# A two-layer-pair model on one Trainium2 core: sums, spreads and scans rearranged around the recurrent layer

### Which function is being tuned?

```python
# state-space layer: decay between tokens of a chunk, one row of sums per head
a_cs = jnp.cumsum(a, axis=-1)
decay = jnp.exp(jnp.where(causal, a_cs[..., :, None] - a_cs[..., None, :], -jnp.inf))
# convolution layer: a norm over 512 channels of each token
mu = jnp.mean(xf, axis=-1, keepdims=True)
var = jnp.mean(jnp.square(xf - mu), axis=-1, keepdims=True)
# recurrent layer, eight heads: gates, their running sums, the scan, a norm per head
log_f = jnp.log(lb + (1.0 - lb) * jax.nn.sigmoid(f_raw))
bc = jnp.cumsum(to_chunks(log_f, HG_DK), axis=3)
o = o * lax.rsqrt(jnp.mean(o * o, axis=-1, keepdims=True) + EPS)
o = (o * gn_g).reshape(B, T, D_HG) * jax.nn.silu(g)
return o @ w_out
```

### Which lines change?

- `spread` uses all 128 rows of `acs_hl` in one product, and the picking matrix holds 0.5 instead of 1, since each part now comes twice.
- Convolution layer: VectorE adds the first three tap sums into `sqsum`, and the mean takes two products, one on `sqsum` and one on the last tile. The variance likewise: VectorE adds the first three squares, and two products are left. ScalarE's third and fourth square wait for VectorE's first addition instead of TensorE.
- `head_sum` of heads 0 to 6: ScalarE copies the squares to fp32r (`sq_high`, in the place of `sqsum`), VectorE writes what is left (`head_square_low`, in slot 3 behind `query_product`, into the place of the squares), and TensorE sums the two parts with ones in fp32r. It waits for the low part where it waited for the square.
- The scans of the last pair move from slot 12 of round 3 to slot 14 of round 3 and slot 1 of round 4.
- Last head: `last_value` multiplies by weight and gate before the root is there and by the root afterwards, and `head_sum(7)`, still in fp32, stands one piece earlier.

```diff
-            dve.memset(ones[:, :], 1.0)
+            step(dve.memset(ones[:, :], 1.0))
+            after()
+            step(dve.tensor_copy(ones_r[:, :], ones[:, :]))
...
-                    rows = slice(h % 2 * 2 * SH, (h % 2 + 1) * 2 * SH)
-                    pe.matmul(mp[h % 2][:, :], pick[rows, hd:hd + 1].to_broadcast([2 * SH, P]), acs_hl[rows, :],
+                    pe.matmul(mp[h % 2][:, :], pick[:, hd:hd + 1].to_broadcast([P, P]), acs_hl[:, :],
                               start=True, stop=True).then_inc(bc_ready, 1)
...
+                pe.wait_ge(acc_added, 1)
+                pe.matmul(mp[0][:, :], ones[:, :], sqsum[:, :], start=True, stop=False)
+                pe.wait_ge(conv_ready, 4)
+                pe.matmul(mp[0][:, :], ones[:, :], acc[:, 3, :], start=False, stop=True).then_inc(mean_ready, 1)
...
                 run(gran, 3)
+                pe.wait_ge(lsq_added, 2)
+                pe.matmul(mp[1][:, :], ones[:, :], sqsum[:, :], start=True, stop=False)
+                pe.wait_ge(lsq_ready, 4)
+                pe.matmul(mp[1][:, :], ones[:, :], sq[:, 1, :], start=False, stop=True).then_inc(var_ready, 1)
...
                 def head_sum(n):
+                    if n == HH - 1:
+                        pe.wait_ge(hsq_ready, n + 1)
+                    else:
+                        pe.wait_ge(hsq_split, n + 1)
...
+                    pe.matmul(mp[2][:, :], ones_r[:, :], sq_high[:, :], start=True, stop=False)
+                    pe.matmul(mp[2][:, :], ones_r[:, :], sq_low[:, n % 2, :], start=False,
+                              stop=True).then_inc(hsum_ready, 1)
...
                 output(HH - 1)
-                run(gran_out, 2)
+                run(gran_out, 1)
                 head_sum(HH - 1)
...
                     act.activation(sq[:, n % 2, :], mp[3][:, :], ACT.Square).then_inc(hsq_ready, 1)
+                    act.activation(sq_high[:, :], sq[:, n % 2, :], ACT.Copy).then_inc(hsq_high, 1)
...
+                dve.wait_ge(lsq_ready, 2)
+                dve.tensor_tensor(sqsum[:, :], sq[:, 0, :], sq[:, 1, :], ALU.add).then_inc(lsq_added, 1)
+                dve.wait_ge(lsq_ready, 3)
+                dve.wait_ge(lsq_added, 1)
+                dve.tensor_tensor(sqsum[:, :], sqsum[:, :], sq[:, 0, :], ALU.add).then_inc(lsq_added, 1)
...
+                def head_square_low(n):
+                    dve.wait_ge(hsq_high, n + 1)
+                    dve.tensor_tensor(sq_low[:, n % 2, :], sq[:, n % 2, :], sq_high[:, :].bitcast(F32),
+                                      ALU.subtract).then_inc(hsq_split, 1)
...
+                def last_value():
+                    n = HH - 1
+                    dve.wait_ge(hsq_ready, n + 1)
+                    dve.wait_ge(hgate_ready, n + 1)
+                    v = value_slot(split0["hg"] + n)
+                    dve.scalar_tensor_tensor(v, mp[3][:, :], prm[:, P_GN + n:P_GN + n + 1], hg[:, n % 3, :], ALU.mult,
+                                             ALU.mult).then_inc(hscaled, 1)
+                    dve.wait_ge(hscaled, n + 1)
+                    dve.wait_ge(hrstd_ready, n + 1)
+                    dve.tensor_tensor(v, v, root[:, :], ALU.mult).then_inc(value_ready, 1)
...
                             elif s == 3:
                                 query_product(n)
+                                if n:
+                                    head_square_low(n - 1)
                             elif s == 4 and n:
                                 head_value(n - 1)
-                                if p == late_pair and k == 12:
-                                    scan(p, 0)
-                                    scan(p, 1)
...
+                            if p == late_pair and k == 14:
+                                scan(late_pair, 0)
+                            elif p > late_pair and k == 1:
+                                scan(late_pair, 1)
```

More of the change, by code:

```diff
@@ L271, in build @@
         ones = sb("ones", [P, P])
+        ones_r = sb("ones_r", [P, P], F32R)
         prm = sb("prm", [P, 4 * P])
@@ L280, in build @@
         wl = sb("wl", [P, HALVES, HALF], F32R)
+        sq_at = nc.sbuf_base() if callable(nc.sbuf_base) else nc.sbuf_base
         sq = sb("sq", [P, 2, L])
@@ L284, in build @@
         rstd = sb("rstd", [P, L])
+        sqsum_at = nc.sbuf_base() if callable(nc.sbuf_base) else nc.sbuf_base
         sqsum = sb("sqsum", [P, L])
@@ L389, in build @@
         rows_out = nc.alloc_sbuf_tensor_at("rows_out", [P, NCH, D], F32, offset=hh_at)
+        sq_high = nc.alloc_sbuf_tensor_at("h_sq_high", [P, L], F32R, offset=sqsum_at)
+        sq_low = nc.alloc_sbuf_tensor_at("h_sq_low", [P, 2, L], F32R, offset=sq_at)
         R = Region()
@@ L455, in build @@
             "lrstd_ready", "ln_ready", "window_ready", "pool_ready"))
+        acc_added, lsq_added = sem("acc_added"), sem("lsq_added")
         sm_zero = sem("sm_zero")
@@ L463, in build @@
         qe_exp, qe_ready = sem("qe_exp"), sem("qe_ready")
+        hsq_high, hsq_split = sem("hsq_high"), sem("hsq_split")
         ho_ready, hsq_ready, hsum_ready, hrstd_ready, hscaled = (sem(s) for s in (
@@ L1244, in head_sum @@
                 def head_sum(n):
-                    pe.wait_ge(hsq_ready, n + 1)
+                    if n == HH - 1:
+                        pe.wait_ge(hsq_ready, n + 1)
+                    else:
+                        pe.wait_ge(hsq_split, n + 1)
                     if n + 1 < HH:
                         pe.wait_ge(kt_ready, n + 2)
-                    pe.matmul(mp[2][:, :], ones[:, :], sq[:, n % 2, :], start=True, stop=True).then_inc(hsum_ready, 1)
+                    if n == HH - 1:
+                        pe.matmul(mp[2][:, :], ones[:, :], sq[:, n % 2, :], start=True, stop=True).then_inc(hsum_ready, 1)
+                        return
+                    pe.matmul(mp[2][:, :], ones_r[:, :], sq_high[:, :], start=True, stop=False)
+                    pe.matmul(mp[2][:, :], ones_r[:, :], sq_low[:, n % 2, :], start=False,
+                              stop=True).then_inc(hsum_ready, 1)
                 gran_out = granules("hg_out", lambda k: hoh[:, k, :], lambda k: hol[:, k, :],
@@ L1662, in conv_pool @@
                     if t >= 2:
-                        act.wait_ge(var_ready, t - 1)
+                        act.wait_ge(lsq_added, 1)
                     act.activation(sq[:, t % 2, :], acc[:, t, :], ACT.Square).then_inc(lsq_ready, 1)
@@ L1666, in conv_pool @@
                 load_root()
-                act.wait_ge(var_ready, 4)
+                act.wait_ge(var_ready, 1)
                 inverse_root(mp[1], 4 * P, lrstd[:, :]).then_inc(lrstd_ready, 1)
@@ L1747, in head_square @@
                     act.activation(sq[:, n % 2, :], mp[3][:, :], ACT.Square).then_inc(hsq_ready, 1)
+                    if n == HH - 1:
+                        return
+                    act.wait_ge(hsq_ready, n + 1)
+                    if n:
+                        act.wait_ge(hsum_ready, n)
+                    else:
+                        act.wait_ge(rstd_ready, pre_round[4] + 1)
+                    act.activation(sq_high[:, :], sq[:, n % 2, :], ACT.Copy).then_inc(hsq_high, 1)
                 def head_root(n):
@@ L1914, in _ @@
             for part in range(4):
-                ins = dve.tensor_copy(pick[part * SH:(part + 1) * SH, :], ident[0:SH, 0:SH])
+                ins = dve.tensor_scalar(pick[part * SH:(part + 1) * SH, :], ident[0:SH, 0:SH], 0.5, None, ALU.mult)
                 if part < 3:
@@ L2468, in conv_pool @@
                 last_taps(3)
+                dve.wait_ge(conv_ready, 2)
+                step(dve.tensor_tensor(sqsum[:, :], acc[:, 0, :], acc[:, 1, :], ALU.add))
                 add_taps(2)
+                dve.wait_ge(conv_ready, 3)
+                dve.tensor_tensor(sqsum[:, :], sqsum[:, :], acc[:, 2, :], ALU.add).then_inc(acc_added, 1)
                 add_taps(3)
@@ L2679, in hgrn @@
                         level_diff(1)
-                head_value(HH - 1)
+                last_value()
                 low(split0["hg"] + HH - 1, hoh[:, HH - 1, :], hol[:, HH - 1, :])
```

### What does the profiler show before the change?

The page is one execution under the profiler, slowest core; times in us unless marked ns, Lnnn a source line. Parts: engine busy times, 40 slices in busy tenths (PEclk is TensorE's granted clock), DMA queues, the critical chain, the costliest instruction groups (busy, mean ns, idle before and its releaser), DMA issues.

```text
span 1848.4 us, 25071 instructions
## 1 busy us (share of the span) xinstructions
PE 1825.0 (99%) x9700; PEld 1467.5 (79%) x9700; DVE 1087.1 (59%) x1673; ACT 546.3 (30%) x1014; POOL 891.8 (48%) x900
## 2 busy tenths in 40 slices
PE   9999999999999999999999999999999999999998
PEld 7888888788777787588888888888777788888887
DVE  7888888985887667653333313368988733333212
ACT  4544454513344330331111100235554221111001
POOL 6444444454533445255555555544433555555553
PEclk9999999999999999999999999999999999999999
DMA  9767677676754579588888888875653788888875
GB/s 242 173 148 160 149 152 160 143 177 143 173 118 103 124 161 237 120 194 182 199 192 191 186 193 195 202 172 136 140 124 75 174 187 192 195 197 191 187 165 136
DMA packets 216975, 309.11 MB, mean 167 GB/s; under 512 B 22750, under 2 KB 171418, under 8 KB 216858
## 3 DMA queue, kind: packets, MB, share of 16 engines
q0 software_dynamic: 42624, 147.87, 46.5%
q1 hardware_dynamic: 170970, 155.93, 27.1%
q10 hardware_dynamic: 3264, 3.71, 0.8%
HBM read 153.12 MB, written 2.10 MB: 84 GB/s over the span
## 4 chain that ended last, share of the span: by engine, by line
PE 89%; DVE 7%; issue 1%; ACT 1%; DMA 1%; POOL 0%; SPq 0%; DVEq 0%; POOLq 0%; ACTq 0%
PE gp L785 23%; PE gp L786 22%; PE gp L787 22%; PE gp L757 2%; PE gp L725 2%; PE gp L732 2%; PE gp L726 2%; PE gp L759 2%; PE gp L758 2%; PE mp L1095 1%; PE mp L1198 1%; PE mp L960 1%; PE mp L1059 1%; DMA wl<-stage 1%; PE mp L948 1%
## 5 line engine op out<-in xcount | busy, mean ns | idle before, releaser
L667 POOL TENSOR_SCALAR wh<-stage 128x1024 fp32r<-128x1024 f32 (+2 forms) x298 | 348.4, 1169 | 832.0 <-PE gp L787 676.2
L785 PE MATMUL gp<-hh,wh 128*128 128x512 f32 x1504 | 600.4, 399 | 1.6 <-DMA wl<-stage 1.3
L786 PE MATMUL gp<-hh,wl 128*128 128x512 f32 x1504 | 586.5, 390 | 0.0
L787 PE MATMUL gp<-hl,wh 128*128 128x512 f32 x1472 | 574.6, 390 | 0.0
L673 POOL TENSOR_SCALAR wl<-stage 128x1024 fp32r<-128x1024 f32 (+3 forms) x296 | 350.5, 1184 | 0.0
L785 PEld LDWEIGHTS gp<-hh,wh 128*128 128x128 f32 x1504 | 282.9, 188 | 72.5 <-issue 16.1
L786 PEld LDWEIGHTS gp<-hh,wl 128*128 128x128 f32 x1504 | 283.0, 188 | 57.3 <-issue 1.4
L787 PEld LDWEIGHTS gp<-hl,wh 128*128 128x128 f32 x1472 | 276.7, 188 | 59.1
L676 POOL DMA_DIRECT2D wl<-stage x296 | 262.2, 886 | 94.1 <-POOL wl L673 84.6
L2500 DVE TENSOR_TENSOR val<-gp,rstd 128x512 f32<-128x512 f32 x44 | 30.4, 692 | 205.5 <-PE gp L787 205.5
L2369 DVE TENSOR_TENSOR xT<-gp,xT 128x512 f32<-128x512 f32 x31 | 21.4, 689 | 194.9 <-PE gp L787 189.9
(11 more groups left out here) (387 smaller groups left out, 2761.5 us busy)
## 6 DMA issues: line engine op xcount, KB each, us to landing
wl<-stage POOLq DMA_DIRECT2D x262, 512.0 KB, 5.3
stage<-ffn_w SPq DMA_DIRECT2D x120, 512.0 KB, 4.4
stage<-ssm_w_in SPq DMA_DIRECT2D x32, 512.0 KB, 4.6
stage<-hg_w_in SPq DMA_DIRECT2D x32, 512.0 KB, 4.4
stage<-ssm_w_in SPq DMA_DIRECT2D x32, 256.0 KB, 5.0
stage<-ssm_w_out SPq DMA_DIRECT2D x16, 512.0 KB, 4.1
stage<-att_w_in SPq DMA_DIRECT2D x14, 512.0 KB, 4.8
stage<-cp_w_in SPq DMA_DIRECT2D x12, 512.0 KB, 6.1
```

The source lines that it names most:

```text
L667: pool.tensor_scalar(wh[:, s, part], stage[:, s, part], 1.0, 1.0, ALU.mult, ALU.mult).then_inc(hi_done, 1)
L785: pe.matmul(bank[:, :], wvh[:, cols], hi(kk), start=start, stop=False)
L786: pe.matmul(bank[:, :], wvl[:, cols], hi(kk), start=False, stop=False)
L787: mm = pe.matmul(bank[:, :], wvh[:, cols], lo(kk), start=False, stop=stop)
```

### How long did it take before?

| | us |
|---|---|
| median of three runs | 1850.15 |
| the profiled execution | 1850.2 |
| its span, first to last instruction | 1848.4 |
| PE busy | 1825.0 |
| DVE busy | 1087.1 |
| POOL busy | 891.8 |
| ACT busy | 546.3 |

### Did it help?

Run time went up by 0.75%.

The changed kernel takes 1864.1 us (median of six runs, 1862.7 to 1865.8) where the kernel before takes 1850.85 (six runs, 1847.9 to 1852.1): a ratio of 1.0075, 95% interval 1.0065 to 1.0085. It is slower by 13.2 us; 1862.7 was forecast. The profiled execution took 1864.4 us (span 1862.6), 14.2 more than the one before.

A forecast was written before the change was run, and what follows sets the result against it. TensorE, busy for 99% of the span, was taken as the bound. The terms -3.0 + 16.6 + 9 - 5.6 - 1.7 - 2.8 + 0 = +12.5 on 1850.2 gave 1862.7 us, range 1850 to 1869.

The forecast's parts named there:

- Spreads: Spread products: one 128-row product takes an ordinary slot, saving 0.18 us for each of 16 pairs, -2.8 us.
- Convolution: Convolution layer: mean and variance need two sums instead of four, with a new 1.8 us wait at the variance; net -1.7 us.
- Waits: Sums of heads 0 to 6: TensorE waits for VectorE's low part at every head but head 1, together +16.6 us.
- Clock falls: Head sums: three waits longer than 2.4 us each make the clock fall, 3 x 3.0 = +9 us (0 to 10).
- More falls: Rival: further clock falls behind head 6's 1.8 us wait and the late weights, +3 to +6 us; chance 0.10.
- Late scans: Recurrent layer, last pair's scans: the 2.6 us state wait and the 3.0 us slow stretch go, -5.6 us.
- Sums on TensorE: Heads 0 to 6: two 0.228 us products replace each 0.885 us fp32 sum, -3.0 us.
- Last head: Last head: the 1.56 us wait for the last low part becomes a 1.8 to 2.2 us weight wait, 0 us net.

The follow-up runs named there:

- kernel 1: The changed kernel with head_sum's one plain fp32 product in place of the two-part sums, without ScalarE's copies and VectorE's low parts: 1846.0 us.
- kernel 3: The changed kernel with plain fp32 sums that wait for the square alone, copies and low parts still made but used by nobody: 1847.2 us.
- kernel 4: The kernel before with one wait more: TensorE's head_sum of heads 0 to 6 also waits for the next head's query_product, no work added: 1865.8 us.
- kernel 6: The kernel before with the late scans alone: 1851.3 us.
- kernel 8: The changed kernel with TensorE running unused 512-column products while it waits for the low part, instead of standing idle: 1861.25 us.
- kernel 9: The kernel before with only the spreads on 128 rows and the fewer convolution sums: 1844.2 us.
- kernel 10: The changed kernel, two-part sums kept, with the low part in slot 2 and both late scans behind the value tiles of their slot: 1847.1 us.
- kernel 5: The kernel before with the two-part sums of heads 0 to 6 alone: 1870.9 us.
- kernel 7: The changed kernel without two-part sums, as kernel 1, with both late scans moved behind the value tiles taken in their slot: 1845.1 us.
- kernel 2: The changed kernel with VectorE making the low part one slot earlier, in slot 2 instead of slot 3 behind query_product: 1846.3 us.

### Why was the prediction right?

The time, the sign and the place came out as forecast; the terms did so less evenly.

- **Spreads, -2.8: right** (-2.8), and the slot is the ordinary one (0.47 us for two products, where two ordinary slots are 0.46). The reading behind it, that a 64-row product holds the array for 0.43, is not shown: 0.43 is what the pair takes, and the gain came at its two ends. The pair, started together, took 0.43, and two products of all rows took 0.47, so there was next to nothing to give up by joining them.
- **Convolution, -1.7: right** (-1.7), with the new wait at the variance, 1.59 idle where 1.8 was forecast. Unforeseen: the fall at 662 us costs 0.75. It moves about: kernels 1, 3, 4, 6, 8, 9 and 10 have one between 439 and 447 instead, kernel 5 one at 666, kernel 7 both, kernel 2 and before neither. Kernels 4, 5 and 6 have the spreads and the convolution of the kernel before, so these two edits are not needed for it.
- **Waits, +16.6: 17.7 measured.** Heads 0, 2, 4 and 6 came at 4.1, 4.6, 3.6 and 1.5 against 3.9, 4.6, 3.6 and 1.8; heads 3 and 5 at 2.2 and 1.7 against 1.4 and 1.3. That the wait is the cost and not the work is shown by runs 3 and 4.
- **Clock falls, +9: right in size, wrong in make-up.** I had three falls of 3.0 each. There are six, mostly shorter (3.4 us of slow clock, 6.8 at head 2). What TensorE loses at each head from before to after, beyond the wait and the shorter sum, is 1.5, 2.1, 1.3, 1.5, 1.6 and 1.6 us: 9.6. Run 8, which takes the falls away, gains 9.7 at the same heads. No run shows the 3.0 us that this term and the late scans take for one slow stretch: the one pair of runs that differs in little else (before and kernel 9) gives 2.8, and the falls at the sums cost 1.3 to 2.1. The 7.6 of the expectations counts 38 slow products and leaves out the slow sums and the small products. That six falls at half the price make the forecast's 9 is luck. "More falls" had 0.10 as a case of its own, with +3 to +6; the falls came and the extra price did not.
- **Late scans, -5.6: right on the spot, for another reason.** In the changed kernel the old wait and its slow stretch are gone: between 1385 and 1400 us of the kernel before TensorE gains 5.7. But kernel 4 gains the same 5.7 there with the old scans, since the wait at head 4's sum takes the stall over. The scans alone give nothing, beside the sums at most 2.6 (with the last head). Kernel 5, also with the old scans, gains 2.2 there, with a wait of 1.3 and a short fall left. In kernels 1, 2, 3, 6 and 8, where no long wait stands at head 4 or TensorE runs through it, a stall comes back at the tile behind the first scan: in the slot they were moved to, I looked at the level behind the scan and not at the tile.
- **Sums on TensorE, -3.0: 2.7** by the slots of run 2, and not to be had in any order that was tried.
- **Last head, 0: right in kind.** The last low part is in time, the weights come late by 1.24 (forecast 1.8 to 2.2); by the traces of before and kernel 1, between 1400 and 1475, -0.6.

Added up, 17.7 + 9.6 - 2.7 - 5.7 - 1.7 - 2.8 - 0.6 and the 0.75 of the fall at 662 make 14.6, where the two profiled executions differ by 14.2. The path was the one forecast: a low part that comes late in VectorE's order, waits at the sums, falls of the clock behind them. Part of the agreement to 1.4 us is luck all the same: in the number and price of the falls, and in a stall that would have gone without the late scans. The split between waits and falls is not exact, since taking away one changes the other: run 8, without the six falls, has a new wait of 2.41.

### What carries over to other kernels?

Before an operand is made on another engine to spare one product, look at what is queued ahead of the operation that makes it; here a saving of 0.39 us on TensorE was paid for with waits of up to 4.6. A stall taken out of a stretch that another engine paces comes back at the next wait (in run 1 waits of 0.66, 0.93 and 1.57 us stand where one of 2.41 was), so price it by the stretch and not by the stall. And try each part of a bundle by itself: spreads and convolution alone gave the lowest time, the late scans alone nothing, and the two-part sums alone more than the whole loss. The last head's part was not run by itself.

### What did the hardware show that was not expected?

- The clock can fall at idle times as short as 1.44 and 1.66 us (heads 6 and 5 after) and 1.30 us (the value tile in kernel 5), while 1.56 us before, 1.66 us at head 6 of kernel 5 and 2.41 us in kernel 9 went without one. The length of a single wait does not tell.
- In these traces a fall lasts 3.4 us in most cases and 6.8 in some (head 2 after, behind the state's wait before). The short kind cost 1.3 to 1.6 us of TensorE's time at the head sums after, the long kind 2.1 there and 2.8 in the one pair that differs in little else (before and kernel 9).
- Two products of 64 rows and 512 columns on different halves of the rows started together, and the next product started 0.43 us later; two of 128 rows take 0.47. Whether each 64-row product held the array for two slots, or the second waited for the first, the trace does not tell. What 128 rows save, 0.17 us a pair, lies in the products ahead and behind. With 128 rows no cost of the broadcast operand is seen: two such products take 0.47 us, two ordinary slots 0.46.
